# Building the diagonal expert weights on VectorE in place of ScalarE, in a one-core diffusion step

**Profile.** One profiled execution on the slowest core, in us unless ns is written; L12 is line 12 of the kernel. 1 busy time (PEld: TensorE's weight loads), 2 busy tenths in 40 slices (PEclk: granted clock), 3 DMA queues, 4 the chain that ended last, 5 costly groups with the idle time before them and its releaser, 6 DMA issues. The chain is left out here.

```text
span 6091.1 us, 64337 instructions
## 1 busy us (share of the span) xinstructions
PE 5012.7 (82%) x18696; PEld 2735.3 (45%) x18696; DVE 3426.8 (56%) x6517; ACT 1536.6 (25%) x4174; POOL 1940.9 (32%) x1567
## 2 busy tenths in 40 slices
PE   5999889897887777777769987998978877777776
PEld 3787467643432232322237873676434332233222
DVE  0366333278777676754504663323787776767544
ACT  0121033000133333333301210330001333333333
POOL 0000000055744545456400000000656544454564
PEclk8999889998899999999979988899989999999999
DMA  5111100588989999999941111014878999999998
GB/s 223 53 47 47 46 1 16 192 317 304 372 333 421 411 421 410 421 409 422 386 180 46 46 47 46 1 47 175 342 294 340 376 421 409 421 411 419 411 421 337
DMA packets 251852, 1589.87 MB, mean 261 GB/s; under 512 B 28848, under 2 KB 38704, under 8 KB 105648
## 3 DMA queue, kind: packets, MB, share of 16 engines
q0 software_dynamic: 221184, 1342.28, 54.4%
q1 hardware_dynamic: 15936, 224.93, 9.7%
q10 hardware_dynamic: 14448, 19.42, 0.9%
HBM read 1581.27 MB, written 5.24 MB: 260 GB/s over the span
## 5 line engine op out<-in xcount | busy, mean ns | idle before, releaser
L759 PE MATMUL banks<-arena 128*128 128x512 f32 x1152 | 644.7, 642 | 326.9 <-PEq L1216 324.2
L1646 DVE SCALAR_TENSOR_TENSOR arena<-arena 128x1024 f32<-128x1024 f32 x512 | 627.6, 1226 | 455.9 <-DMA arena<-in_peer_uv,eidx 436.4
L365 POOL DMA_INDIRECT arena<-in_peer_uv,eidx x512 | 656.1, 1281 | 659.2 <-POOLq L364 626.0
L346 POOL DMA_INDIRECT arena<-in_peer_uv,eidx x512 | 601.9, 1176 | 371.2 <-POOLq L345 224.8
L761 PE MATMUL banks<-arena 128*128 128x512 f32 x1152 | 613.5, 615 | 0.0
L332 POOL COPY late<-arena 128x640 f32 x16 | 11.4, 721 | 1868.7 <-POOLq L331 1868.7
L417 ACT ACTIVATE late<-late 128x1 f32<-128x1 f32 (+1 forms) x1026 | 208.1, 203 | 1366.2 <-ACTq L416 1365.7
L759 PEld LDWEIGHTS banks<-arena 128*128 128x128 f32 x1152 | 201.0, 197 | 724.5 <-issue 723.8
L422 ACT ACTIVATE arena<-ident,late 128x128 f32<-128x128 f32 x1088 | 436.4, 401 | 251.4 <-ACTq L421 117.3
L1646 DVE SCALAR_TENSOR_TENSOR ring<-ring,arena 128x1024 f32<-128x1024 f32 x256 | 313.8, 1226 | 278.6 <-DMA ring<-in_peer_uv,eidx 276.0
L833 PE MATMUL banks<-hT,ring 128*128 128x320 f32 x1536 | 432.5, 433 | 2.9 <-PEq L830 2.9
(11 more groups left out here) (255 smaller groups left out, 7467.3 us busy)
## 6 DMA issues: line engine op xcount, KB each, us to landing
ring<-in_wblk SPq DMA_DIRECT2D x106, 2048.0 KB
arena<-in_peer_uv,eidx POOLq DMA_INDIRECT x1024
arena<-in_lnrows ACTq DMA_DIRECT2D x6, 1024.0 KB, 6.8
arena<-in_sk ACTq DMA_DIRECT2D x4, 1024.0 KB, 9.2
hT<-in_peer_uv,eidx POOLq DMA_INDIRECT x256
ring<-in_peer_uv,eidx POOLq DMA_INDIRECT x256
x<-in_x_sample ACTq DMA_DIRECT2D x1, 2048.0 KB, 18.2
late<-in_state ACTq DMA_DIRECT2D x32, 64.0 KB, 1.8
```

Of the source, the lines that this page charges most:

```text
L346: nc.gpsimd.indirect_dma_start(grow[j], None, ins["peer_uv"], bass.IndirectOffsetOnAxis(ap=eidx[:, n, r:r + 1].bitcast(U32), axis=0)).then ...
L365: nc.gpsimd.indirect_dma_start(gslot[j], None, ins["peer_uv"].rearrange("(e h) d -> e (h d)", h=2), bass.IndirectOffsetOnAxis(ap=eidx[:, n ...
L759: nc.tensor.matmul(banks[:, 4, :], diag[n], row[:, 0:CB], start=start, stop=stop, skip_group_check=True).then_inc(diag_used, 1)
L1646: V.scalar_tensor_tensor(u, u, 1.0, h2[:, t - 1, :], ALU.mult, ALU.mult, accum_out=av[:, r:r + 1])
```

**Timings so far.**

- median of 3 runs: 6099.92 us (6092.92 to 6104.74)
- the profiled execution: 6092.92 us, span 6091.1 us
- busy share of the span: TensorE, VectorE, ScalarE, GpSimd: 82%, 56%, 25%, 32%
- DMA engines while latent tiles are mixed: share 9 in tenths, 409 to 422 GB/s in most slices
- row gathers (queue q0): 1342.28 MB, 54.4% of 16 engines' span

**Reference program.**

```python
def peer_mixer(h, w_query, sub_keys, u_tab, v_tab):
    ...   # expert: (T, 8, 16) indices by two levels of top-16; gate: softmax of their scores
    def block(args):
        xb, eb, gb = args
        a = jax.nn.gelu(jnp.einsum('td,thkd->thk', xb, u_tab[eb]), approximate=False)
        return jnp.einsum('thk,thkd->td', gb * a, v_tab[eb])
```

**Change tried.** Of the three ScalarE instructions of a latent row (Gelu, product with the gate, diagonal) only Gelu stays. VectorE builds the diagonal with one `tensor_scalar` that multiplies the identity by two columns, the Gelu result and the gate. It does so one row late: the diagonal of row r-1 comes behind the dot of row r and ahead of the piece, and that of a tile's last row behind the first dot of the next tile, or, in the last tile, behind its last dot. VectorE now waits for Gelu and for a free diagonal tile. The context tile keeps its diagonals on ScalarE.

```diff
             def gelu(first, last):
                 act.wait_ge(dots_ready, 1)
                 act.sem_inc(dots_ready, -1)
-                return nc.scalar.activation(av[:, first:last], av[:, first:last], ACT.Gelu)
+                nc.scalar.activation(av[:, first:last], av[:, first:last], ACT.Gelu).then_inc(gelu_ready, 1)
...
-                        gelu(0, SLOTS).then_inc(gelu_ready, 1)
+                        gelu(0, SLOTS)
...
-                def row_weight(t, r):
-
-                    gelu(r, r + 1)
-                    act.drain()
-                    nc.scalar.activation(wv[:, r:r + 1], av[:, r:r + 1], ACT.Copy, scale=gates[t % 2][:, r:r + 1])
-                    act.drain()
-                    diagonal(r % DIAGS, wv[:, r:r + 1])
-
                 for t in range(1, NT):
                     for r in range(SLOTS):
-                        row_weight(t, r)
+                        gelu(r, r + 1)
                         if r == 2 and t > 1:
                             deliver_sum(h2[:, t - 2, :])
...
+                def diagonal(r, gate_of):
+                    dve.wait_ge(gelu_ready, 1)
+                    dve.sem_inc(gelu_ready, -1)
+                    dve.wait_ge(diag_used, 1)
+                    dve.sem_inc(diag_used, -1)
+                    V.tensor_scalar(diag[r % DIAGS], ident[:], av[:, r:r + 1], gate_of[:, r:r + 1],
+                                    ALU.mult, ALU.mult).then_inc(diag_ready, 1)
+
                 def peer_dve(t):
                     for r in range(SLOTS):
...
                         dve.drain().then_inc(dots_ready, 1)
+                        if r:
+                            diagonal(r - 1, gates[t % 2])
+                        elif t > 1:
+                            diagonal(SLOTS - 1, gates[(t - 1) % 2])
                         if r % 4 == 3:
                             piece(r // 4, t)
...
                 for t in range(1, NT):
                     peer_dve(t)
+                diagonal(SLOTS - 1, gates[(NT - 1) % 2])
```

**Outcome.** New time over old: 1.0086, so slower.

The change takes 6154.96 us (median of 4; 6143.78 to 6162.59) against 6102.33 us of the kernel before (4 runs): ratio 1.0086, 95% interval 1.0068 to 1.0104, so 53 us slower. The profiled execution of the change happens to be quicker than every timed one (6114.04 us), because its parts outside the latent mixer took 29 us less than in the profile before. (Its first latent dot came at 1723.84 us; in the profiles of the kernel before and of the four experiments, two of which share the change's code up to there, it came at 1737.75 to 1746.25 us. There the two profiles differ by 25.6 us in layer 0 (1289.7 to 1315.3) and 24.6 us in layer 1 (1290.5 to 1315.1), together 50 us, which is the size of the timed loss.

What follows compares the result with a forecast made beforehand. The prediction took the DMA gathers as the bound. Savings of 6 x 0.7 + 2 x 0.5, some 5 us, less a little for the shorter queue, took 4 us off 6099.9: 6096 us, between 6078 and 6118.

Steps and rivals of the forecast that it cites:

- The limit: Latent mixer, stretches with heavy pieces: DMA engines full at share 1.01 and 421 GB/s, so gathers hide engine work.
- The term that was mis-sized: VectorE, each latent row: the added 128x128 tensor_scalar, estimated at 0.24 us, about 0.25 us a row.
- The prediction's own way to slower: Second-level choices: 5 us added against 3.7 us waiting; queue drains 1 us at 24 pieces, 6124 us; chance of slower 0.20.
- The buffers: Eight slot buffers queue several gathers, so engine work costs time only where buffers come free too late.
- The delay: Weights built one dot later hold each slot 1 to 2 us longer, shortening the queue by less than one gather.
- The tile boundary: Six tile boundaries: ScalarE delivers the sum about 1 us sooner, counted as 6 x 0.7 us saved.
- The end of a layer: End of each layer: the last diagonal comes about 0.5 us sooner, counted as 2 x 0.5 us saved.

**Why the prediction was wrong.**

The prediction was 6096 us, a gain of 4 us; the change cost 53 us. The main cause is VectorE's time: each of 1,024 latent rows costs it 0.48 us more, and in the rows with the pieces of the expert choice it had less than that to spare. Adding that load alone to the kernel before, as a filler of the same steps, with the weights still made by ScalarE and without delay, made it 0.70% slower (0.53 to 0.87), 40 of the 53 us. The step of the prediction that failed is that the gathers stay the limit: its sum counted nothing for VectorE's added work, and only a little for the later frees of the slots.

- **The limit.** The prediction held that the gathers bound the mixer, at 421 GB/s with the DMA engines full. That is true of the kernel before, and it took the limit to stay there. In rows 36 to 56 of a tile, with the second-level pieces (read in tile 3 of layer 0), VectorE no longer waits for data at all after the change, and the DMA engines fall to 373 GB/s.
- **The term that was mis-sized.** The added tensor_scalar was put at 0.25 us a row, from two rows of other widths. The pitch of back-to-back rows grew from 1.35 to 1.83 us, 0.48 us: 0.35 us between the dot's accumulator read and the diagonal, for the drain and four semaphore steps that had not been counted, and some 0.26 us from the diagonal to the next dot, less the 0.12 us that two dots had between them before. So the operation itself added about what had been counted, and the wait ahead of it about as much again. With the diagonal put ahead of the dot's drain the 0.35 us vanished and the pitch was 1.64 us; the mixer's loss fell from 50 to 28 us. The filler, which waits for no Gelu, sat behind the same 0.35 us, so Gelu, which the profile names as the releaser there, is not the cause.
- **The size against the slack.** The prediction saw the danger: 3.7 us of slack in twenty rows against 5 us of work. With 0.48 us it is 9.6 against 3.7, a deficit of 5.9 us; the stretch grew by 6.3 us (49.6 to 55.9, the mean of six choice tiles). The prediction's own way to slower, 1 us at each of 24 such pieces and 6124 us in all, had this place right and the size too small: 6.3 us over four pieces is 1.6 us each, and it left out the first-level pieces. Cutting the second-level pieces in half, with the same total work, brought the stretch from 56.2 back to 50.1 us. The first 36 rows, mostly with first-level pieces, lose 3.3 us a tile more: four rows and a piece take VectorE 4 x 1.83 + 3.12 = 10.4 us, and four gathers 10.0.
- **The buffers.** The prediction let eight slots absorb such an overload. Of the 9.6 us that a choice tile had lost by row 56, only 2.3 us came back, 1.5 in rows 56 to 84 and 0.8 behind them.
- **The delay.** It was right that diagonals a row later cost little: the delay alone, with all work left on ScalarE, cost 0.14% (0.04 to 0.23). The load alone and the delay alone add up to 0.84% of the 0.86 by the ratios, and to 47 of the 53 us by the medians. In the mixer itself they make 42 of 50 us; with the filler alone more came back in rows 56 to 84 (67.6 us against 69.2 in the change). That the later slots hinder this recovery is likely, but was not isolated.
- **The tile boundary.** The prediction had ScalarE deliver a tile's sum sooner, which was to save 0.7 us at each of six boundaries. TensorE does start the next tile sooner, 8.10 us after its first dot instead of 8.67 (means of six), and GpSimd issues its next gather 12.05 us after it instead of 13.16. The fall of their idle times there, from 6.79 to 4.07 us and from 9.18 to 6.28, is no measure of it: with the delay alone they fell as far, to 4.21 and 6.21 us, while the starts came no sooner (8.81 and 13.17 us), since the old tile's work itself ends later: TensorE falls idle 4.60 us after that dot with the delay alone, 1.88 us after it in the kernel before. What was gained did not show in the time: the first 16 rows take 44.4 us instead of 42.8, and 44.6 with the filler alone, so VectorE's load outweighs it.
- **The end of a layer.** The prediction had the last diagonal come 0.5 us sooner after the last dot. TensorE's last work comes 1.15 us later: from the start of the last dot to that of the last pair of matmuls is 4.73 us instead of 3.58, since the diagonal of row 126 waits behind dot 127 and TensorE has two rows left to do.

In the last tile of each layer, which chooses nothing, 3 us are lost, in steps that are all there by row 88, ahead of the norm of the tile before. The filler alone loses 2.9 us there, so it is VectorE's load again; what it holds up there was not followed.

**What to carry to other kernels.**

Where a transfer queue hides an engine's work, the slack is that of the heaviest stretch, not of the average: here VectorE was busy 56% of the span, and had 3.7 us to spare in twenty rows. Price work moved to an engine by the pitch between its neighbours, with the drains and semaphore steps that come along, and put the semaphore steps ahead of a drain, under an operation that is still running. Work of fixed size that meets a steady stream is, where the engine has little to spare, better cut into even pieces than into few large ones: here that took the stretch of the second-level pieces from 56.2 to 50.1 us.

**What the runs showed of the hardware.**

A drain with two waits and two decrements behind it left VectorE idle 0.35 us although the semaphores were charged. The same waits and decrements put ahead of the drain, under an operation of 1.2 us, left almost none (3.7 us of idle time in 1,024 rows). A tensor_scalar of 128x128 with two column scalars took 0.347 us in the median, one of 128x1024 in the norm took 0.840 us: eight times the columns for 2.4 times the time. The Trainium skill, VectorE: DVE Perf Modes, section "The TRN2 errata — SBUF-src ops pay a fixed extra latency per instruction", says that many small tiles pay a fixed cost each; the trace agrees, with an estimate of about 0.28 us that do not grow with the columns (0.347 less 128 times 0.55 ns, the slope between the two widths).
